# A third buffer for the first table's picked rows, a 65-candidate routing search, and attention scores computed two blocks per visit

### Which function is being tuned?

```python
# attention: 8 heads, two score maps (m) each, 512 prompt tokens in blocks of 128, and 32 sample tokens
s = einsum('bqhmd,bkhmd->bhmqk', q, k) * 64 ** -0.5
s = where(visible, s - slopes * dist, -inf)
p = softmax(s)
a = p[:, :, 0] - lam * p[:, :, 1]
return einsum('bhqk,bkhe->bqhe', a, v)

# expert layer: 544 tokens, 8 heads, 128 keys per half, top 16
q = (xb @ w_q).reshape(n, 8, 2, 128)
s = einsum('nhpc,hpkc->nhpk', q, sub_keys)
v1, i1 = top_k(s[:, :, 0], 16)
v2, i2 = top_k(s[:, :, 1], 16)
cand = (v1[..., :, None] + v2[..., None, :]).reshape(n, 8, 256)
best, sel = top_k(cand, 16)
eidx = i1 * 128 + i2, taken at sel
gate = softmax(best)
hid = gelu(einsum('nd,nhkd->nhk', xb, u_tab[eidx]))      # u_tab, v_tab: 16384 x 2048
return einsum('nhk,nhkd->nd', gate * hid, v_tab[eidx])
```

### What was edited?

The picked rows of the first table get three buffers in place of two; the hidden rows move to another place of the SBUF to make room, and the semaphores of both tables' picks become one set. The second search of the routing looks at 65 sums in place of 256: of the sorted values v1 and v2, entry (a, b) is kept in blocks of 16, and the place found is turned back into a and b by shifts. The search for the keys reads its last scores straight from PSUM, and the order of the steps in the loop over heads changes. In attention, TensorE computes the scores of two query blocks in one visit, the second block into banks 2 and 3. The rounding left over at the end of a head is done by ScalarE after the next head's eviction of the values.

```diff
+N_CAND = 4 * TOPK + 1
...
+        def s_bank(q):
+
+            return 4 - 2 * (q % 2)
...
-        hid, e = view(tmp, 0, 2, ND)
-        slotT, e = view(tmp, e, 3, ND)
+        hid, _ = view(arena, BIG + OAB_N - 2 * ND, 2, ND)
+        slotT, e = view(tmp, 0, 3, ND)
...
-        pick_u = [view(tmp, e, 1, D)[0][:, 0, :], view(arena, 3 * D, 1, D)[0][:, 0, :]]
-        e += D
+        pick_u = [view(tmp, e, 1, D)[0][:, 0, :], view(arena, 3 * D, 1, D)[0][:, 0, :], view(tmp, e + D, 1, D)[0][:, 0, :]]
+        e += 2 * D
...
-        u_picked, v_picked = [sem(f"u_picked{b}") for b in range(2)], [sem(f"v_picked{b}") for b in range(4)]
+        picked = [sem(f"picked{b}") for b in range(4)]
+        U_LOADS = [len(range(b, PICKS, 3)) for b in range(3)] + [0]
...
             def take_u(k):
-                if k >= 2:
-                    pool.wait_ge(dotted, k - 1)
+                if k >= 3:
+                    pool.wait_ge(dotted, k - 2)
                 if k == TAIL:
                     pool.wait_ge(pk["x_in"], 16 * 8)
-                pool.indirect_dma_start(pick_u[k % 2], None, t["u"], bass.IndirectOffsetOnAxis(index_of(k), 0))\
-                    .then_inc(u_picked[k % 2], 16)
+                pool.indirect_dma_start(pick_u[k % 3], None, t["u"], bass.IndirectOffsetOnAxis(index_of(k), 0))\
+                    .then_inc(picked[k % 3], 16)
...
                     if q == 0:
                         wait_first(at["vt"], h + 1)
-                    else:
+                    elif q % 2 == 0:
                         wait_first(at["m"], h * 10 + 2 * q)
                     if q == 4:
                         u = fill(u, ATT_FILL["os"])
                         wait_first(at["cache_in"], h * 32 + 32)
                         wait_first(at["obs"], h * 2 + 1)
-                    for m in range(2):
-                        r = slice(64 * m, 64 * m + 64)
-                        if q < 4:
-                            mm = nc.tensor.matmul(psum[:, 4 + m, 0:P * (q + 1)], qh[r, q * P:(q + 1) * P],
-                                                  kh[r, 0:P * (q + 1)], start=True, stop=True)
-                        else:
+                        for m in range(2):
+                            r = slice(64 * m, 64 * m + 64)
                             nc.tensor.matmul(psum[0:NS, 4 + m, :], qh[r, NP_:NT], kc[r, :], start=True, stop=True)
-                            mm = nc.tensor.matmul(psum[0:NS, 7 - m, 64 * m:64 * m + NS], qh[r, NP_:NT],
-                                                  kh[r, NP_:NT], start=True, stop=True)
-                        mm.then_inc(at["s"], 1)
+                            nc.tensor.matmul(psum[0:NS, 7 - m, 64 * m:64 * m + NS], qh[r, NP_:NT],
+                                             kh[r, NP_:NT], start=True, stop=True).then_inc(at["s"], 1)
+                    elif q % 2 == 0:
+                        for j in (q, q + 1):
+                            for m in range(2):
+                                r = slice(64 * m, 64 * m + 64)
+                                nc.tensor.matmul(psum[:, s_bank(j) + m, 0:P * (j + 1)], qh[r, j * P:(j + 1) * P],
+                                                 kh[r, 0:P * (j + 1)], start=True, stop=True).then_inc(at["s"], 1)
...
+            late = []
             for h in range(HEADS):
                 act.wait_ge(at["pvt"], h + 1)
                 nc.scalar.activation(vt[:, 0:4, :], psum[:, 6, :].rearrange("p (b n) -> p b n", b=4), ACT.Copy)
                 nc.scalar.activation(vt[0:NS, 4, :], psum[0:NS, 7, 0:P], ACT.Copy).then_inc(at["vt"], 1)
+                round_later(late)
                 u = serve(u, ATT_FILL["vt"])
...
-                u = serve(u, ATT_FILL["obs"], later)
+                u = serve(u, ATT_FILL["obs"], late)
                 if h == HEADS - 1:
                     round_branch(oa_hi, OA, 6, HEADS)
                 act.wait_ge(at["oss"], h + 1)
                 nc.scalar.activation(ort, aux[0], ACT.Sqrt, bias=eps, scale=1.0 / DH).then_inc(at["rt"], 1)
-                round_later(later)
+            round_later(late)
...
+                    if q % 2:
+                        dve.wait_ge(at["a"], h * 5 + q)
                     for m in range(2):
                         dve.wait_ge(at["s"], h * 10 + (2 * q + m + 1))
                         if q < 4:
                             nc.vector.scalar_tensor_tensor(
-                                out=sc[:, m, 0:w], in0=ndist[:, q, 0:w], scalar=slope, in1=psum[:, 4 + m, 0:w],
+                                out=sc[:, m, 0:w], in0=ndist[:, q, 0:w], scalar=slope, in1=psum[:, s_bank(q) + m, 0:w],
...
-                scores = [psum[:, bank, q * P:(q + 1) * P] for q in range(4)] + [last[0:NS, :]]
+                scores = [psum[:, bank, q * P:(q + 1) * P] for q in range(4)] + [psum[0:NS, bank + 1, 0:P]]
                 rest = tiles(work, 0, NKEY)
                 o = half * TOPK
                 first, second = tiles(tv, o, o + 8), tiles(tv, o + 8, o + 16)
                 first_i, second_i = tiles(tiu, o, o + 8), tiles(tiu, o + 8, o + 16)
 
                 dve.wait_ge(pk["s"], i * 2 + (step + 1))
-                nc.vector.tensor_copy(scores[4], psum[0:NS, bank + 1, 0:P])
-                dve.drain()
+                dve.sem_inc(turn, 1)
...
-                four = [P, QT, TOPK, TOPK]
-                nc.vector.tensor_tensor(cand.rearrange("p q (a b) -> p q a b", a=TOPK),
-                                        tv4[:, :, 0, :].unsqueeze(3).to_broadcast(four),
-                                        tv4[:, :, 1, :].unsqueeze(2).to_broadcast(four), ALU.add)
+                for r in range(4):
+                    n, w = 1 << r, TOPK >> r
+                    four = [P, QT, n, w]
+                    nc.vector.tensor_tensor(
+                        cand[:, :, TOPK * r:TOPK * (r + 1)].rearrange("p q (a b) -> p q a b", a=n),
+                        tv4[:, :, 0, n - 1:2 * n - 1].unsqueeze(3).to_broadcast(four),
+                        tv4[:, :, 1, 0:w].unsqueeze(2).to_broadcast(four), ALU.add)
+                nc.vector.tensor_tensor(cand[:, :, 4 * TOPK:N_CAND], tv4[:, :, 0, TOPK - 1:TOPK], tv4[:, :, 1, 0:1],
+                                        ALU.add)
...
-                nc.vector.tensor_scalar(selu[:, 2], selu[:, 0], 15, None, ALU.bitwise_and)
-                dve.drain()
-                nc.vector.tensor_copy(abf, selu[:, 1:3])
+                nc.vector.tensor_scalar(selu[:, 2], selu[:, 0], TOPK - 1, TOPK, ALU.bitwise_and, ALU.bitwise_or)
+                dve.drain()
+                nc.vector.tensor_tensor(selu[:, 0], selu[:, 2], selu[:, 1], ALU.logical_shift_left)
+                dve.drain()
+                nc.vector.tensor_scalar(selu[:, 2], selu[:, 0], TOPK - 1, None, ALU.bitwise_and)
+                nc.vector.tensor_scalar(selu[:, 0], selu[:, 0], 4, None, ALU.logical_shift_right)
+                dve.drain()
+                nc.vector.tensor_tensor(selu[:, 1], selu[:, 2], selu[:, 1], ALU.logical_shift_right)
+                dve.drain()
+                nc.vector.tensor_copy(abf, selu[:, 0:2])
...
-                                        iota[:, 0:TOPK].unsqueeze(1).unsqueeze(1).to_broadcast(four),
+                                        iota[:, 1 - a:TOPK + 1 - a].unsqueeze(1).unsqueeze(1).to_broadcast(four),
...
                 best_of(cols)
+                keys_of(0, cols)
+                split_e(7, i, 4)
                 top_keys(i, 2)
-                split_e(7, i, 4)
-                keys_of(0, cols)
+                keys_of(1, cols)
                 split_e(8, i, 4)
-                keys_of(1, cols)
...
             def tail_dot(k):
-                dve.wait_ge(u_picked[k % 2], 16 * (k // 2 + 1))
+                dve.wait_ge(picked[k % 3], 16 * (k // 3 + 1))
...
-                dve.wait_ge(v_picked[n % 4], 16 * (n // 4 + 1))
+                dve.wait_ge(picked[n % 4], 16 * (U_LOADS[n % 4] + n // 4 + 1))
...
```

More of the change, by code:

```diff
@@ L206, in program @@
         outs, sq_added = sem("outs"), sem("sq_added")
-        pe_turn = sem("pe_turn")
+        turn = sem("turn")
         staged, stage_out = sem("staged"), [sem("stage_out0"), sem("stage_out1")]
@@ L495, in program @@
         assert KD * NT <= OAB_N
-        cand, e = view(arena, BIG, QT, TOPK * TOPK)
+        cand, e = view(arena, BIG, QT, N_CAND)
         tv, e = view(arena, e, QT, 2 * TOPK)
@@ L499, in program @@
         work, e = view(arena, e, QT, NKEY)
-        last, e = view(arena, e, 1, NKEY)
-        last = last[:, 0, :]
-        cwork, e = view(arena, e, QT, TOPK * TOPK)
+        cwork, e = view(arena, e, QT, N_CAND)
         bestv, e = view(arena, e, QT, TOPK)
@@ L528, in program @@
             OH.append(oh.rearrange("p (j n) a -> p j n a", j=2))
-        pick_u = [view(tmp, e, 1, D)[0][:, 0, :], view(arena, 3 * D, 1, D)[0][:, 0, :]]
-        e += D
+        pick_u = [view(tmp, e, 1, D)[0][:, 0, :], view(arena, 3 * D, 1, D)[0][:, 0, :], view(tmp, e + D, 1, D)[0][:, 0, :]]
+        e += 2 * D
```

(12 more changed lines are left out.)

### What did one profiled run look like?

One profiled execution on the slowest core, in us unless ns is written; L12 is line 12 of the kernel. 1 busy time (PEld: TensorE's weight loads), 2 busy tenths in 40 slices (PEclk: granted clock), 3 DMA queues, 4 the chain that ended last, 5 costly groups with the idle time before them and its releaser, 6 DMA issues.

```text
span 4963.0 us, 80148 instructions
## 1 busy us (share of the span) xinstructions
PE 4887.3 (98%) x34297; PEld 4554.9 (92%) x34297; DVE 3129.3 (63%) x3897; ACT 1621.5 (33%) x1802; POOL 721.7 (15%) x608
## 2 busy tenths in 40 slices
PE   8999999999999999999999999999999999999999
PEld 7999999999999999989999999999999888888887
DVE  6555544444546343323499989987666578877787
ACT  5444323223444222122332234443222222222223
POOL 0000000000000000000000033333333223322321
PEclk9999999999999999999999999999999999999999
DMA  7432333223333432232332379888889899999996
GB/s 270 154 105 98 105 92 87 81 81 129 107 114 119 156 107 89 91 105 72 110 116 95 102 283 341 340 339 326 338 330 339 302 338 349 342 343 340 343 347 223
DMA packets 250783, 1010.85 MB, mean 204 GB/s; under 512 B 48224, under 2 KB 128224, under 8 KB 148192
## 3 DMA queue, kind: packets, MB, share of 16 engines
q1 hardware_dynamic: 162368, 547.93, 31.7%
q0 software_dynamic: 69536, 439.17, 23.6%
q10 hardware_dynamic: 18624, 20.06, 1.1%
HBM read 919.81 MB, written 87.24 MB: 203 GB/s over the span
## 4 chain that ended last, share of the span: by engine, by line
PE 77%; DVE 13%; DMA 5%; DVEq 2%; issue 1%; ACT 1%; POOL 1%; ACTq 0%; SPq 0%
PE psum L1405 20%; PE psum L967 14%; PE psum L1164 11%; PE psum L1311 10%; PE psum L938 8%; PE psum L1183 4%; DVE e_lo L2259 3%; DMA arena<-in_u,eidx 3%; DMA tmp<-in_u,eidx 2%; PE psum L915 1%; DVE arena L2443 1%; DVE tmp L2443 1%; DVE tmp L2474 1%; PE psum L899 1%; DVE tmp L2469 1%
## 5 line engine op out<-in xcount | busy, mean ns | idle before, releaser
L2259 DVE TENSOR_TENSOR e_lo<-ring,e_hi 128x2048 fp32r<-128x2048 f32 x268 | 614.3, 2292 | 285.0 <-ACT e_hi L1670 269.0
L1670 ACT ACTIVATE e_hi<-ring 128x2048 fp32r<-128x2048 f32 x268 | 513.9, 1918 | 784.1 <-PE psum L1405 639.1
L1311 PE MATMUL psum<-h_hi,e_hi 128*128 128x384 f32 x2016 | 691.3, 343 | 24.1 <-DVE e_lo L2259 24.1
L1311 PE MATMUL psum<-h_hi,e_lo 128*128 128x384 f32 x2048 | 690.4, 337 | 0.0
L1311 PE MATMUL psum<-h_lo,e_hi 128*128 128x384 f32 x2016 | 681.2, 338 | 0.0
L1405 PE MATMUL psum<-e_hi,c_hi 128*128 128x512 f32 x1536 | 600.0, 391 | 8.9 <-issue 4.3
L1405 PE MATMUL psum<-e_lo,c_hi 128*128 128x512 f32 x1536 | 598.5, 390 | 0.0
L1405 PE MATMUL psum<-e_hi,c_lo 128*128 128x512 f32 x1536 | 598.3, 390 | 0.0
L967 PE MATMUL psum<-p_hi,e_lo 128*128 128x272 f32 x1792 | 517.4, 289 | 0.0
L1311 PEld LDWEIGHTS psum<-h_hi,e_hi 128*128 128x128 f32 x2016 | 380.4, 189 | 29.3 <-DVE e_lo L2259 17.2
L1311 PEld LDWEIGHTS psum<-h_hi,e_lo 128*128 128x128 f32 x2048 | 385.8, 188 | 0.0
(11 more groups left out here) (487 smaller groups left out, 10449.6 us busy)
## 6 DMA issues: line engine op xcount, KB each, us to landing
ring<-in_weights SPq DMA_DIRECT2D x200, 1024.0 KB, 5.1
ring<-in_uT SPq DMA_DIRECT2D x128, 1024.0 KB, 6.7
ring<-in_v_halves SPq DMA_DIRECT2D x128, 1024.0 KB, 7.2
hid<-tmp POOLq DMA_DIRECT2D x128, 192.0 KB, 6.6
gates<-arena POOLq DMA_DIRECT2D x12, 2048.0 KB, 13.3
arena<-hid SPq DMA_DIRECT2D x32, 768.0 KB, 9.0
arena<-gates SPq DMA_DIRECT2D x32, 768.0 KB, 12.9
gate_in<-tmp ACTq DMA_DIRECT2D x64, 136.0 KB, 4.8
```

The lines of the kernel that those rows point to most:

```text
L1311: mm = nc.tensor.matmul(psum[:, 2 + r % 2, 0:ND], w, h[:, c, 0:ND], start=(c == 0 and i == 0), stop=(c == KD - 1 and i == 2))
L1670: nc.scalar.activation(hi_slot(n, reg), e_raw[n % R], ACT.Copy).then_inc(w_rounded, 1)
L2259: nc.vector.tensor_tensor(e_lo[n % R], e_raw[n % R], as_f32(hi_slot(n, reg)), ALU.subtract)\
```

### What were the times without the change?

| what | us |
|---|---|
| median of 3 runs | 4976.09 |
| lowest, highest | 4969.15, 4979.53 |
| profiled execution, its own time | 4964.75 |
| its span | 4963.0 |
| TensorE busy | 4887.3 (98%) |
| VectorE busy | 3129.3 (63%) |
| ScalarE busy | 1621.5 (33%) |
| GpSimd busy | 721.7 (15%) |

### What was predicted before the run?

The prediction took TensorE to bound the kernel, with only its waits to win back: about 6 us in attention, 12 in routing, 7 in picks. 4976 - 25 = 4951 us, between 4938 and 4966.

### Did it help?

Faster: a run takes 0.91% less time than it did.

| | before | changed |
|---|---|---|
| median, us | 4977.81 (4 runs) | 4929.59 (4 runs) |
| lowest, highest, us | 4969.15, 4981.62 | 4922.84, 4930.0 |
| profiled execution, us | 4964.75 | 4929.54 |
| its span, us | 4963.0 | 4928.0 |

The ratio is 0.9909, 95% interval 0.9896 to 0.9922: 39 to 52 us faster. The forecast was 4951 us, between 4938 and 4966. The kernels of the experiments were timed in two later sets of runs, in which the kernel before had medians of 4969.89 us (22 runs) and 4974.36 us (13 runs). The changed kernel was not timed again in them, so a difference to it can hold some of the 8 us by which the median of the kernel before moved from set to set.

What follows compares the result with a forecast made beforehand.

Steps and rivals of the forecast that it cites:

- the third term: Pick stage: a third buffer starts each gather one dot earlier, so most waits for picked rows fall, about 7 us.
- about 7 us: Pick stage: most of VectorE's waits for picked rows and TensorE's 11.0 us behind them fall, about 7 us won back.
- about 12 us: Routing: most of TensorE's 13.1 us of waits for table-row splits go through shorter searches and more evenly spaced splits.
- The estimate of 0.22 us for a search over 65 sums: Routing: each of 25 searches per head shrinks from 418 ns at 256 candidates to 0.22 us, saving 5 us per head.
- the seven waits of 13.1 us: Routing: TensorE's waits for the next table row's split, about 1.9 us each, to be mostly removed, about 12 us.
- about 6 us: Attention: three waits for evicted transposed values, 5.0 us, go as ScalarE evicts before rounding; paired score visits add 1 us.
- the 1 us forecast: Attention: paired score visits keep all score matmuls and drop two of five interruptions per head, estimated at 1 us.
- The way to a slower kernel: Pick stage: earlier gathers delay table rows in busy DMA engines, growing the stage some 35 us, to 4990 us; slower: 0.03.

### Why was the forecast right in kind and too small?

Forecast were 4951 us, 25 us less than before, from three sets of TensorE's waits: about 6 us in the attention, 12 us in the routing, 7 us in the gathers of picked rows. Measured were 4929.6 us, 48 us less by the medians and 39 to 52 us by the ratio's interval. The step that failed is the size of the third term.

**The main cause: a third buffer for the gathers.** With it alone the kernel took 4950.8 us against 4969.9 for the kernel before in the same set of runs, 19 us less. With the picked rows alone put back into two buffers, layout included, the changed kernel took 4949.0 us, 19.5 us over the changed kernel by the medians of two sets and 27 us over it when each is set against the kernel before of its own set. It is the largest part both ways. With its new memory layout in place but two buffers used, the kernel took 4977.5 us against 4974.4 before, so the layout is not what helps.

The mechanism shows in the traces. The picked rows are used from about row 22 of the first table's 128 rows on. Up to row 72 the program asks for five picks in three rows, and TensorE needs 10.21 us for a row, so it asks for a pick every 6.13 us. In the kernel before, a mean of 9.5 us pass from the start of a gather's instruction on GpSimd to the start of its dot on VectorE, the dot takes 2.3 us, and some 0.6 us pass before the next gather into that buffer is started: 12.4 us, and with two buffers in turn a pick every 6.2 us. This sum alone does not say what sets the pace, as half a round is the pace whatever holds it up. The landings say it: with two buffers the picked rows landed a median of 0.3 us before their dot began, so VectorE took them as they came, while with three they lay ready for 5.2 us, and the picks came every 6.06 to 6.08 us. VectorE makes the dots in program order between the splits. Where it waited for picked rows, it fell behind, and TensorE waited for splits. Of the 9.4 us that TensorE was idle from row 22 to row 78, 4.9 us are two waits in rows 74 and 75:

```profile
3425.93 0.44 PE L1311 MATMUL psum<-h_hi,e_hi 128*128 128x384 f32 x1 [2.28 <-DVE e_lo L2259]
...
3438.83 0.44 PE L1311 MATMUL psum<-h_hi,e_hi 128*128 128x384 f32 x1 [2.66 <-DVE e_lo L2259]
```

From row 72 on a row takes 8.43 us and the program asks for 74 picks in 50 rows, one every 5.70 us. That this tighter pace is what makes the two long waits fits, but it was not tried.

**The missed step: "about 7 us" for the picks.** That a third buffer would take away waits behind the gathers was right, the size was not: this term measured 15.7 us between the two traces and 19 us in the times. Three readings made it too small.

- It took 7 of the 11.0 us that TensorE waited there. With the third buffer 9.1 us of them went; 1.8 us in rows 20 and 21 did not, and did not hang on the gathers.
- It priced a wait by its idle time alone. From row 22 to row 78 TensorE was idle for 9.4 us before (577.0 less 567.57 busy), yet the stretch shrank by 15.7 us. The two waits of over 2 us were each followed by 3.4 us at TensorE's lower clock, half speed, which costs 1.7 us each: 3.4 us. Around a wait the last matmul's whole duration of some 337 ns is shown as busy, where one starts every 176 ns in the unbroken stream, and the first one after it is followed after some 276 ns. That is 0.26 us for each of seven waits, 1.8 us. About 1.1 us are left unassigned.
- It read one execution of a kernel whose time scatters. Five kernels with two buffers took 577.0, 580.1, 583.4, 586.5 and 591.1 us for rows 22 to 78, and that of before was the shortest; the three kernels with three buffers took 561.3 us each. The times say the same: 4964 to 4985 us in 39 runs of before, and only 4950.8 to 4952.6 us in five runs when nothing but the third buffer was added. The execution that the forecast rested on, 4964.75 us, was 8.5 us better than the median of those 39, 4973.25. The profile's chain of waits had warned of it: a fifth of the span ran through VectorE and DMA transfers, not TensorE.

**Routing: "about 12 us".** Right. Alone it gave 12.5 us in time (4957.4 against 4969.9) and 13.9 us between rows 2 and 17 (317.5 to 303.6). The estimate of 0.22 us for a search over 65 sums measured 0.220 and 0.215. Of the seven waits of 13.1 us all but 0.5 us went, and the stretch fell by 14.3 us in the changed kernel: the 12.6 us and 0.26 us for each wait as above come to that within 0.2 us. How much of it is the new order and how much the shorter search was not tried.

**Attention: "about 6 us".** Right in the trace, with the reason that was given, and too small in time. The stretch fell by 8.0 us. The later rounding is worth 6.7 us of them: without the paired visits the stretch is 432.0 us, against 438.7 before. Of these, 5.0 us are the three waits for the evicted values and 1.7 us a spell of the lower clock right behind the second of them. Of the four kernels that still had these waits three showed one such spell behind one of them, and of the four without the waits none did; the forecast had no term for it. The paired visits saved 1.3 us in the trace, near the 1 us forecast, and nothing in time: 4927.2 us without them, 4929.6 with them. The attention's part alone gave 11.8 us in time; the 4 us over its trace are not explained, so this term may have been undersized too.

The three parts alone sum to 43.4 us (19.1 + 12.5 + 11.8). All together gave 48 us in their own set of runs, and 40 us if the changed kernel's 4929.6 us is set against the 4969.9 us that the parts were measured from. Within that spread they add up. Of the 23 us that the forecast fell short of the 48, some 12 us lie in the picks by the times and some 6 us in the attention; the 5 us left are less than the median of the kernel before moved between sets.

**The way to a slower kernel**, earlier gathers that hold up the table rows in busy DMA engines, did not occur: the 128 rows of the first table landed 5.4 us after their issue (median) where it had been 6.7, and the DMA share in that stage went from 0.88 to 0.90. Each gather did take longer, about 9.5 us to land against 7.6 to 7.9, but the third buffer has room for that.

### What carries over to other kernels?

A busy share of 98% on TensorE does not clear the other engines. Where the chain of waits runs through a DMA and a consumer by turns, add up issue, landing, use and reissue, divide by the buffers, and compare with the pace that the program asks for; here 12.4 / 2 = 6.2 us against 6.13 us. It was short by 1% only, and a third buffer gave 19 us. Look also at how long the data had lain ready before its use: 0.3 us where the transfer was what was waited for, 5.2 us where it was not. In all three stages here, removing waits gave more than their idle time in one execution: edges and clock came on top, and the pick stage varied from run to run. Work made ready earlier, as the paired scores, gives nothing while its consumer stands in front of something else in its program.

### What did the runs show of the hardware?

TensorE's clock after short waits. Stretches of 5 us of the kernel before (TensorE's busy us and matmuls first, granted clock and DMA share near the end of the row), the first beginning right behind a wait of 2.28 us, the second some 1 us behind one of 2.66 us:

```profile
3426.00:3431.00 5.00, 5.00 (x20) 5.00 (x21) 0.00 (x0) 0.27 (x1) 0.66 (x1) 0.66 0.99 418
3440.00:3445.00 5.00, 5.00 (x21) 5.00 (x21) 1.48 (x3) 0.00 (x0) 1.69 (x3) 0.66 0.99 346
```

and of the changed kernel, which does not wait there:

```profile
3426.00:3431.00 5.00, 5.00 (x30) 5.00 (x30) 3.79 (x3) 0.00 (x0) 2.39 (x1) 1.00 1.02 415
```

Each row shows TensorE busy for all 5 us, but with 20 and 21 matmuls instead of 30: in part of the stretch the granted clock was at 1.2 and not 2.4 GHz. In the traces of all five kernels with two buffers a fall stands between 3422 and 3447 us, in a wait of TensorE for a split (2.3 to 5.9 us) or within 1.6 us behind it, and in none of the three with three buffers. Ten matmuls fewer in 5 us, at 176 ns each, are the 1.7 us that such a fall costs. The Trainium skill, page "TensorE: Matmul & The Clock Gate", section "Part 1: The HAM clock gate (the "warmup" mystery)", says that the clock is held back unless activity releases it; the trace agrees, in that these falls stood with idle time of TensorE.

A gather landed later with more of them in flight: two in turn landed in a median of 7.6 to 7.9 us, three in turn in 9.4 to 9.5 us, as the stage's traffic rose from 328 to 344 GB/s.
